# A chunked recurrence scan: small products relaid over four array quadrants, reads and turns moved up

## The edit

- z, the values, the turns and the logs are laid out so that consecutive 64x64 products go to all four quadrants: output rows and, for the values, the PSUM room change (`late`, columns 256 on, instead of `sa`); z of one of the two heads is kept with its two chunks swapped.
- The turns are products with a 64x64 identity, 16 for each instead of four 128x128 transposes. Two of them come ahead of z; the copies to SBUF take the new layout, and the value products now wait for z's copy.
- The logs are 16 products of 64x64 instead of four of 128x128, in both banks of `early`.
- The rate products of the next group alternate with the gate product of the group after it, which is cut into four.
- The state reads (`scan_read`) of a step follow that step's `scan_sa` instead of opening its `scan_new`.

```diff
+    def pe_rate_beside_gate(self, pe, n, rate, gate):
+        for i in range(4):
+            at = slice(i * P, (i + 1) * P)
+            rates = pe.matmul(rate[:, at], self.up_a[self.rows(n), at], self.lora_a[self.rows(n), self.at(n)], start=True, stop=True)
+            gates = pe.matmul(gate[:, at], self.lora_w[self.rows(n + 1), self.at(n + 1)], self.up_w[self.rows(n + 1), at],
+                              start=True, stop=True)
...
     def pe_logs(self, pe, n, room):
...
         for i in range(4):
-            ins = pe.matmul(room[:, i * P:(i + 1) * P], self.log_w[n % 2][:, i * P:(i + 1) * P], of, start=True, stop=True)
+            for f in range(2):
+                for k in range(2):
+                    r, to, at = slice(CH * k, CH * k + CH), slice(CH * f, CH * f + CH), i * P + CH * f
+                    ins = pe.matmul(room[to, k * BANK + CH * i:k * BANK + CH * i + CH], self.log_w[n % 2][r, at:at + CH], of[r, k, :],
+                                    start=True, stop=True)
...
-            def turn(n, s, ps):
+            def turn(n, s, ps, first, crossed=0):
                 f = feats[groups[n][0]]
                 for i in range(PAIRS):
-                    ins = pe.transpose(ps[:, i * P:(i + 1) * P], f[:, s, i, :], c["ident"])
+                    for h in range(2):
+                        for k in range(2):
+                            at = h * BANK + first + i * CH
+                            ins = pe.matmul(ps[rows(k ^ (h & crossed)), at:at + CH], f[rows(h), s, i, rows(k)], eye[rows(h), :],
+                                            start=True, stop=True)
...
+                if n and outs(n - 1):
+                    pe.wait_ge(out_act, outs(n - 1))
+                turn(n, 0, out_ps, 0, 1)
+                turn(n, 2, out_ps, 256)
                 pe.wait_ge(act_done, RWKV_ACT(n, "wx0"))
                 pe.wait_ge(dve_done, RWKV_DVE(n, "wx1"))
-                tiles(late, 0, wx[:, 1], wx[:, 0], 0, 0).then_inc(pe_done, 1)
-                if n and outs(n - 1):
-                    pe.wait_ge(out_act, outs(n - 1))
-                turn(n, 0, bank(out_ps, 0))
-                turn(n, 2, bank(out_ps, 1))
-                turn(n, 3, bank(sa_ps, 0))
+                tiles(late, 0, wx[:, 1], wx[:, 0], 0, 1).then_inc(pe_done, 1)
+                turn(n, 3, sa_ps, 0)
 
             def value(n):
...
                 pe.wait_ge(dve_done, RWKV_DVE(n, "gram_k1"))
+                pe.wait_ge(act_done, RWKV_ACT(n, "z"))
...
-                            r, to = rows(k), (4 * h + i) * CH
-                            ins = pe.matmul(sa_ps[r, BANK + to:BANK + to + CH], gk[dr][r, h, i, 0, :], vt[r, tile, at:at + CH],
+                            r, to = rows(k), h * BANK + 256 + i * CH
+                            ins = pe.matmul(late[rows(k ^ h), to:to + CH], gk[dr][r, h, i, 0, :], vt[r, tile, at:at + CH],
...
             def solved(n):
...
-                tiles(late, 0, z, av, 0, 0).then_inc(pe_done, 1)
+                tiles(late, 0, z, av, 1, 0).then_inc(pe_done, 1)
...
-            def scan_new(n, step):
+            def scan_read(n, step):
                 dr, tile = groups[n]
                 k = order(dr)[step]
                 r = rows(k)
                 if tile < 4:
+                    if step == 0 and n < last:
+                        pe.wait_ge(dve_done, RWKV_DVE(n + 1, "diag_x"))
...
                     scan_sa(n - 1, 0)
+                    scan_read(n - 1, 0)
                 if n <= last:
                     four(n)
...
                     scan_sa(n - 1, 1)
+                    scan_read(n - 1, 1)
                 if n < last:
                     pe.wait_ge(dve_done, RWKV_DVE(n, "eight"))
                     of.pe_logs(pe, n + 1, logs_room)
...
+                if n + 1 < last:
+                    of.pe_rate_beside_gate(pe, n + 1, rate_room, gate_room)
+                elif n < last:
                     of.pe_rate(pe, n + 1, rate_room)
-                if n + 1 < last:
-                    of.pe_gate(pe, n + 2, gate_room)
```

More of the change, by code:

```diff
@@ L2236, in pe_rate @@
         ins.then_inc(self.rate_gated, 1)
+    def pe_rate_beside_gate(self, pe, n, rate, gate):
[4 more added lines that the diff above has]
+                              start=True, stop=True)
+        rates.then_inc(self.rate_gated, 1)
+        gates.then_inc(self.gated, 1)
     def pe_logs(self, pe, n, room):
@@ L2269, in act_exps @@
             act.wait_ge(self.keys_grown, n)
-        to = self.decays(n, 1 - self.groups[n][0]).rearrange("p i c t -> p (i c) t")
-        act.activation(to, room.rearrange("p (x t) -> p x t", t=CH), ACT.Exp, scale=-0.5 * self.rate)
-        act.activation(self.growth, room, ACT.Exp, scale=0.5 * self.rate).then_inc(self.exps, 1)
+        of = room.rearrange("p (c n) -> p c n", c=2)[:, :, 0:256].rearrange("p c (i t) -> p c i t", t=CH)
+        to = self.decays(n, 1 - self.groups[n][0]).rearrange("p i c t -> p c i t")
+        act.activation(to, of, ACT.Exp, scale=-0.5 * self.rate)
+        act.activation(self.growth.rearrange("p (i c t) -> p c i t", i=4, c=2), of, ACT.Exp, scale=0.5 * self.rate).then_inc(self.exps, 1)
     def act_bonus(self, act, n):
@@ L2363 @@
 RWKV_HEAD = Marks("gram_b", "gram_n", "square")
-RWKV_PE = Marks("four", "step4", "eight", "step8", "step16", "ux", "mh", "wx", "gram_k", "z", "turn0", "turn1", "turn2",
+RWKV_PE = Marks("four", "step4", "eight", "step8", "step16", "ux", "mh", "wx", "gram_k", "turn0", "turn1", "z", "turn2",
                 "value", "solved", "way")
@@ L2422, in both, with by_head, by_pair @@
             return ps.rearrange("p (h n) -> p h n", h=2)[:, :, first:first + 256]
+        def by_head(part):
+            return part.rearrange("p i (h t) -> p h i t", h=2)
+        def by_pair(ps, first):
+            return both(ps, first).rearrange("p h (i t) -> p h i t", t=CH)
         def by_bank(part):
@@ L2435, in rwkv_scan @@
         of = GroupFeatures(st, c, v, groups, inputs, feats, pe_done, scan_pe)
-        logs_room, rate_room, gate_room = bank(early, 0), bank(late, 0), bank(late, 1)
+        logs_room, rate_room, gate_room = early, bank(late, 0), bank(late, 1)
         @block.tensor
@@ L2581, in solved @@
                             at = k * BANK + 256 + i * CH
-                            ins = pe.matmul(sa_ps[rows(h), at:at + CH], tok[dr][rows(k), 0, i, rows(h)], z[rows(k), h, i, :],
+                            r = rows(k ^ h)
+                            ins = pe.matmul(sa_ps[rows(h), at:at + CH], tok[dr][r, 0, i, rows(h)], z[r, h, i, :],
                                             start=True, stop=True)
@@ L2613, in scan_new @@
                                       start=(step == 0 and i == 0), stop=False, skip_group_check=True)
+            def scan_new(n, step):
+                dr, tile = groups[n]
+                r = rows(order(dr)[step])
                 pe.wait_ge(scan_dve, SCAN(n, f"sa{step}"))
@@ L2646, in _ @@
             of.pe_gate(pe, 1, bank(out_ps, 0))
-            of.pe_logs(pe, 0, bank(late, 0))
+            of.pe_logs(pe, 0, late)
             pe.wait_ge(of.opened, 2)
@@ L2903, in _ @@
             of.act_gate(act, 1, bank(out_ps, 0))
-            of.act_exps(act, 0, bank(late, 0))
+            of.act_exps(act, 0, late)
             of.act_bonus(act, 0)
@@ L2933, in _ @@
                 act.mul(by_bank(z), both(late), -1.0).then_inc(act_done, 1)
-                act.wait_ge(pe_done, RWKV_PE(n, "turn0"))
+                act.wait_ge(pe_done, RWKV_PE(n, "turn1"))
                 if n >= 2:
                     act.wait_ge(scan_dve, SCAN(n - 2, "new1"))
-                act.copy(wide(tok[dr][:, 0]), bank(out_ps, 0)).then_inc(act_done, 1)
-                act.wait_ge(pe_done, RWKV_PE(n, "turn1"))
-                act.copy(wide(tok[dr][:, 1]), bank(out_ps, 1)).then_inc(act_done, 1)
+                act.copy(by_head(tok[dr][:, 0]), by_pair(out_ps, 0)).then_inc(act_done, 1)
+                act.copy(by_head(tok[dr][:, 1]), by_pair(out_ps, 256)).then_inc(act_done, 1)
                 act.wait_ge(pe_done, RWKV_PE(n, "turn2"))
-                act.copy(wide(tok[dr][:, 2]), bank(sa_ps, 0)).then_inc(act_done, 1)
+                act.copy(by_head(tok[dr][:, 2]), by_pair(sa_ps, 0)).then_inc(act_done, 1)
                 act.wait_ge(pe_done, RWKV_PE(n, "value"))
-                act.copy(all_of(av), bank(sa_ps, 1)).then_inc(act_done, 1)
+                act.copy(by_bank(av), both(late, 256)).then_inc(act_done, 1)
                 whole(n, "solved", xs[dr], late)
```

## The computation

```python
def wkv_scan(s0, r, decay, k, v, kk, b, reverse, emit):
    def step(s, inp):
        r_t, w_t, k_t, v_t, kk_t, b_t = inp
        sa = jnp.einsum('bhij,bhj->bhi', s, kk_t)
        s = s * w_t[:, :, None, :] - sa[..., None] * b_t[:, :, None, :] + v_t[..., None] * k_t[:, :, None, :]
        y = jnp.einsum('bhij,bhj->bhi', s, r_t) if emit else None
        return s, y
    s_final, ys = lax.scan(step, s0, xs, reverse=reverse)
...
    for d in range(2):                      # both directions: context first, then the tokens
        s_ctx, yc = wkv_scan(s0, rc, decay_c, k_c, vc, kkc, b_c, reverse, ctx_out)
        _, yl = wkv_scan(s_ctx, r, decay_l, k_l, v, kk, b_l, reverse, True)
```

## Where the time went without the edit

| what | value |
|---|---|
| median of 3 runs | 3194.7 us (3193.54 to 3204.92) |
| profiled execution | 3200.95 us, span 3199.1 us |
| TensorE products (PE) busy, whole span | 2862.5 us (89%) |
| weight loads (PEld) | 2210.9 us (69%) |
| VectorE (DVE), ScalarE (ACT), GpSimd (POOL) | 1529.5, 1069.8, 131.3 us |
| the recurrence stage | about 962 to 1258 us of the span |

### Profiler output for the unedited kernel

The page is one execution under the profiler, slowest core; times in us unless marked ns, Lnnn a source line. Parts: engine busy times, 40 slices in busy tenths (PEclk is TensorE's granted clock), DMA queues, the critical chain, the costliest instruction groups (busy, mean ns, idle before and its releaser), DMA issues. The chain is left out here.

```text
span 3199.1 us, 53678 instructions
## 1 busy us (share of the span) xinstructions
PE 2862.5 (89%) x23146; PEld 2210.9 (69%) x23146; DVE 1529.5 (48%) x2511; ACT 1069.8 (33%) x1933; POOL 131.3 (4%) x122
## 2 busy tenths in 40 slices
PE   7899988988989998778999998898887988899997
PEld 3588766766767886356887876566656866788876
DVE  5623247344446665674555233455445436445422
ACT  6411367332224443213222232554224132422222
POOL 0000000000012453000000000000000000000000
PEclk9899999989989999898999999999888999899999
DMA  8412200134100002202332223312211122223321
GB/s 312 129 53 60 44 1 1 53 111 127 55 1 4 4 4 59 82 1 92 92 99 86 91 76 107 94 58 63 60 59 38 47 79 74 66 86 93 93 87 65
DMA packets 221629, 224.39 MB, mean 70 GB/s; under 512 B 27345, under 2 KB 192721, under 8 KB 221330
## 3 DMA queue, kind: packets, MB, share of 16 engines
q1 hardware_dynamic: 221090, 219.78, 22.6%
q10 hardware_dynamic: 304, 1.18, 0.1%
HBM read 207.61 MB, written 12.80 MB: 69 GB/s over the span
## 5 line engine op out<-in xcount | busy, mean ns | idle before, releaser
L212 DVE TENSOR_TENSOR second_w_low<-second_w_raw,second_w_high 128x1024 fp32r<-128x1024 f32 (+1 forms) x236 | 282.2, 1197 | 493.0 <-ACT second_w_high L208 492.3
L208 ACT CAST second_w_high<-second_w_raw 128x1024 fp32r<-128x1024 f32 (+1 forms) x236 | 241.4, 1025 | 695.7 <-PE ffn_in_acc L233 248.5
L231 PE MATMUL ffn_in_acc<-ffn_h_high,second_w_high 128*128 128x512 f32 x704 | 281.1, 399 | 6.6 <-DVE ffn_h_low L674 6.0
L232 PE MATMUL ffn_in_acc<-ffn_h_low,second_w_high 128*128 128x512 f32 x704 | 278.5, 396 | 0.0
L233 PE MATMUL ffn_in_acc<-ffn_h_high,second_w_low 128*128 128x512 f32 x704 | 278.4, 395 | 0.0
L212 DVE TENSOR_TENSOR first_w_low<-first_w_raw,first_w_high 128x1024 fp32r<-128x1024 f32 x91 | 110.7, 1223 | 256.1 <-ACT first_w_high L208 255.8
L208 ACT CAST first_w_high<-first_w_raw 128x1024 fp32r<-128x1024 f32 x91 | 94.5, 1046 | 209.1 <-PE attn_in_acc L233 80.2
L231 PEld LDWEIGHTS ffn_in_acc<-ffn_h_high,second_w_high 128*128 128x128 f32 x704 | 134.0, 190 | 38.2 <-issue 8.8
L231 PE MATMUL attn_in_acc<-attn_h_high,first_w_high 128*128 128x256 f32 (+1 forms) x416 | 144.0, 346 | 14.4 <-DVE attn_h_low L406 14.4
L233 PEld LDWEIGHTS ffn_in_acc<-ffn_h_high,second_w_low 128*128 128x128 f32 x704 | 134.1, 190 | 30.0
L232 PEld LDWEIGHTS ffn_in_acc<-ffn_h_low,second_w_high 128*128 128x128 f32 x704 | 134.1, 191 | 29.8 <-issue 0.7
(11 more groups left out here) (830 smaller groups left out, 6360.3 us busy)
## 6 DMA issues: line engine op xcount, KB each, us to landing
second_w_raw<-in_ffn_w_gate SPq DMA_DIRECT2D x44, 512.0 KB, 3.8
second_w_raw<-in_ffn_w_up SPq DMA_DIRECT2D x44, 512.0 KB, 3.8
second_w_raw<-in_ffn_w_down SPq DMA_DIRECT2D x40, 512.0 KB, 3.5
first_w_raw<-in_rec_w_in SPq DMA_DIRECT2D x33, 512.0 KB, 3.9
second_w_raw<-in_w_in SPq DMA_DIRECT2D x24, 512.0 KB, 3.9
second_w_raw<-in_w_branch_gate SPq DMA_DIRECT2D x24, 512.0 KB, 4.0
first_w_raw<-in_attn_w_in SPq DMA_DIRECT2D x22, 512.0 KB, 3.9
first_w_raw<-in_attn_ada_w SPq DMA_DIRECT2D x12, 512.0 KB, 8.1
```

The source lines that it names most:

```text
L208: act.copy(self.view(self.high[b % self.splits], b), self.view(self.raw[self.ring[b]], b)).then_inc(self.high_done, 1)
L212: dve.tensor_tensor(self.view(self.low[b % self.splits], b), self.view(self.raw[self.ring[b]], b), self.view(self.high[b % self.splits], b ...
L231: pe.matmul(out, sh, mh, start=(first and j == 0), stop=False)
L232: pe.matmul(out, sh, ml, start=False, stop=False)
```

## Measured

The kernel now needs 0.73% more time.

The kernel became slower: 3221.7 us (median of 4 runs, 3219.43 to 3223.91) against 3197.9 us, a ratio of 1.0073 with a 95% interval of 1.0053 to 1.0092. The profiled executions span 3221.6 and 3199.1 us.

What follows compares the result with a forecast made beforehand. The prediction took TensorE's queue, held up in places by evictions, to bound the kernel where the change acts. About 2.1 us a group over eleven groups gave 23 us, taken as 20: 3175 us, range 3158 to 3192.

Steps and rivals of the forecast that it cites:

- TensorE's queue is what bounds the stage: Recurrence stage, about 296 us: TensorE seldom without work, held up in places by the evictions; VectorE about 61%, ScalarE 44% busy.
- Solved, z, values and logs: 64x64 products on TensorE, four quadrants alternating: solved saves about 0.5 us, value and z 0.4 each, logs 0.4 a group.
- the rates with the gate beside them: Gate product, 1.19 us a group, runs beside the rates in other rows of TensorE's array: saves about 0.6 us.
- The term of the state reads: One of a group's two 1.3 us reads moves into TensorE's wait for VectorE before "four", in eight groups: saves 0.65 us.
- what lies behind the grams counts: Only savings after a group's grams shorten the time: solved 0.5, logs 0.4, reads 0.65, gate 0.6, about 2.1 us a group.
- the sum was 23 us: Recurrence stage: 2.1 us a group saved over eleven groups gives 23 us, of which 20 was taken.
- The wait at the grams: Next group's grams start when VectorE's last feature product ends, so what z and value save before them is waited away.
- The turns: Turns as products cost 3 x 0.77 us in place of 3 x 0.55, but two fill the wait for the halved copies.
- The way to the other side that I named: ScalarE's z, turn and value copies start later, gating value products and next grams: about 0.9 us a group added, about 3205 us.
- The chance of slower, 0.07: Whole kernel: slower 0.07, against faster by over 0.5% 0.62 and within 0.5% 0.31.

## Looking back

### Why the prediction was wrong

The main cause: TensorE's instructions come over a DMA queue in blocks of 256 (16 KB each, one packet of the queue), and the change made TensorE run out of them. It turned 12 transposes of a group into 48 float32 products, four log products into 16 and one gate product into four. A float32 product is two loads and two products in TensorE's list, a transpose is one of each, so this needs 85 blocks in the stage instead of 74. In the trace the fetches of two following blocks start no closer than 3.3 us, before and after, 3.85 us on average after the change. A block that is all 64x64 products in four quadrants would be worked off in about 1.9 us, by an estimate from the trace (32 loads with their products in 0.47 us, four times). So TensorE stands still at its end. In the changed kernel each of the 51 stops over 0.3 us ended 1.19 to 1.59 us after a packet had landed, and only then, 1.05 to 2.04 us later, did the next packet start. These stops took 50.7 us of the stage instead of 8.8, ate up the 23.1 us by which TensorE's work did fall, and made the stage 17.2 us longer (the kernel 3221.7 us against 3197.9).

- **"TensorE's queue is what bounds the stage" was right, and what fills the queue was missed.** I took the time of the stage as TensorE's work plus its waits for other engines. There was a third bound, the pace at which its instructions arrive. It already showed in the kernel before, in the idle time of TensorE that no engine ended ("issue"), but the stops at block ends took only 8.8 us of about 310 there. I read that label as nothing.
- **The durations of the products were nearly right, and the step after them failed.** Solved, z, values and logs cost 4.6, 5.1, 4.5 and 3.8 us less over the stage, forecast at 0.5, 0.4, 0.4 and 0.4 us in each of eleven or twelve groups; the rates with the gate beside them cost 5.9 us less, forecast at 0.6 us a group. The term of the state reads, 0.65 us in eight groups, came to little: moved alone, in the kernel before, they filled 2.9 us of the wait for VectorE before "four" (11.7 to 8.8 us) but were busy for 13.1 us instead of 10.5. The step that failed is "what lies behind the grams counts", 2.1 us in each of eleven groups: work taken from TensorE is time only if the next instruction has arrived. The prediction gave the arrival of instructions no term; the stops for it grew by 41.9 us.
- **That the sum was 23 us and TensorE's work fell by 23.1 us (277.2 to 254.1) is chance.** The sum leaves out z and the values, as waited away before the next grams, and the turns, which rose by 4.7 us; the measured fall has them all in it. It also counts the reads in eleven groups, where only eight have them; with eight for the reads and ten for the gate it is 21 us. The wait at the grams that was to take the saving of z and the values hardly showed in the changed kernel: 0.2 us for VectorE and 1.6 us for ScalarE over the stage.
- **The turns were priced by busy time, 0.55 us against 0.77 for each, and judged to fit into a wait.** Their real cost was the list. Two of three turns as products, alone in the kernel before, left TensorE's work as it was and made the kernel 0.35% slower (3209.9 against 3201.5 us). With two of the three turns made whole again in the changed kernel (not the same two) the slowdown fell from 0.73% to 0.42%.
- **The count is not the whole story.** With the logs and the gate put back too, the kernel had three blocks more than before and 10.2 us less of TensorE's work, and was still 0.24% slower (3208.5 us), because its stops were 16.6 us longer than before. Where TensorE stops at a block's end anyway, a faster set inside the block only reaches that end sooner. 48 products a group that nobody reads, put into the kernel before, made it 25 us slower; of the 27.4 us that the profiled stage grew, 18.5 us were such stops and 8.9 us work that fitted into no other wait.
- **The way to the other side that I named was another one.** I feared that z's copy and the turn copies on ScalarE would come too late. With z ahead of the turns again the changed kernel was no faster (3227.0 us, 0.92% above before), though z then waited 8.7 us for its own operands. In the changed kernel itself the value products waited 3.4 us for z's copy, and the grams 1.6 us for ScalarE's copies, small beside the 41.9 us of added stops.
- **The chance of slower, 0.07, was too small,** and the range of 3158 to 3192 us knew of no mechanism that grows with the number of instructions, in a change that adds 2,700 of them.

The Trainium skill, "Runtime: NRT & Kernel Launch", section "Instruction fetch mechanics", says that the instruction memory is refilled in 16 KiB blocks of 256 instructions, and the queue's packets here agree (183 of 16 KB for 47,002 entries). The same section says that this is mostly hidden because instructions are issued more slowly than they are fetched. The trace disagrees: 64 loads and products go out in 0.47 us, at that pace a block of them would last 1.9 us, and 50.7 us of the stage were not hidden.

It stays open why a block is asked for only when the one ahead of it has begun, and why a stop ends only 1.2 to 1.6 us after a block has landed (in the changed kernel one packet was in at 1109.49 us, and TensorE went on at 1110.88). Whether the quadrant layouts pay in a form with fewer instructions than the kernel before wasn't tried. What the moved reads bring alone is not settled by the times (ratio 0.9987, 0.9971 to 1.0003); the trace shows 0.3 us.

### What to carry to other kernels

Count the instructions of an engine, not only its busy time: where small float32 products follow each other without a wait, compare the time that 256 entries of the list take with the distance of the packets on the instruction queue. If they run close, a change that splits one product into four can lose more in fetching than it wins in the array, and what a faster layout saves can be waited away too, as it was here with three blocks more than before. Idle time marked "issue" in the middle of a uniform set, every 128 loads or so, is the sign.

### What was not expected of the hardware

- The instruction queue, 1.7% of the DMA engines' time in the stage and 4 GB/s, set TensorE's pace: a packet of 16 KB took about 1.1 us (medians of 1.04 to 1.12 us), yet in none of the eight kernels' stages did two start less than 3.26 us apart (the least distances were 3.26 to 3.35 us). In the changed kernel no packet of the stage started before TensorE had begun the block ahead of it.
- 48 products of 64x64 a group that depend on nothing and are read by nobody cost as much (ratio 1.007) as the whole change (1.0073).
